# A hybrid attention decoder block on eight cores: shorter query sets swept between longer ones, and projections dealt out against VectorE's time as well as TensorE's columns

## The chip, the cores and the metric

The kernel runs on the 8 cores of one Trainium2 chip. Each core computes half of the query blocks of one of the four sequences in the batch, and no core talks to another. The metric is the device time in microseconds (us) of the slowest core.

## The reference, cut to what matters

One layer of a decoder block over 4 sequences of 4096 tokens behind 16 meta tokens, width 1024. Two attention branches of 16 heads with 64 values each share the normed input u; MLA has low-rank projections and a rotary part, FoX has a forget gate that adds cum[t] - cum[s] to every score.

```python
u = rmsnorm(h, pre_norm_g)
proj = u @ w_in                     # cq, ckv, k_pe, z_mla, fq, fk, fv, f_logit, z_fox, gate_a, gate_b
q  = rmsnorm(cq) @ w_uq ;  kv = rmsnorm(ckv) @ w_ukv          # MLA: 64 + 32 rotary per head
o_mla = causal_attention(q_m, k_m, v_mla, MLA_SCALE)
cum   = cumsum(log_sigmoid(f_logit + b))
o_fox = causal_attention(fq, fk, fv, FOX_SCALE, cum)
y_mla = (o_mla * silu(z_mla)) @ w_br_mla
y_fox = (o_fox * silu(z_fox)) @ w_br_fox
mixed = (sigmoid(gate_a) * y_mla + sigmoid(gate_b) * y_fox) @ w_out
h = h + rmsnorm(mixed, post_norm_g)
```

## The kernel before, in words

Each engine has its program written out by hand, and waits on counting semaphores of the others; nothing but the order of the code decides what runs when.

**Preamble** (to 166 us of the span): the 33 blocks of 128 tokens are normed and transposed into `uT`, the low-rank MLA inputs are computed, and so are most of the projections of the first MLA head pair.

**Attention** (166 to 1802 us): 16 *units*, one for each branch and pair of heads, MLA then FoX for pair 0, then pair 1 and so on (`UNITS`). In a unit, 8 *sets* (M, head) are swept: M is a quarter of the core's 2048 queries (512 of them), and a set with M = 0, 1, 2, 3 has 3, 7, 11 and 15 *groups* of two key blocks, 72 groups in a unit. The order of the sets is the table `SETS`. TensorE computes the scores of a group (L615: 2 x 512 columns into one of two PSUM tiles `ST`), ScalarE its exponentials (L790, into one of four `PT`), GpSimd masks the groups on the diagonal (L1204), and TensorE multiplies by the values (L632: 1024 columns into one of two PSUM tiles `OP`) three groups later (`LAG`). Scores of group n wait for the exponentials of group n - 2. The last three of a set's groups touch the diagonal, two of them with a mask.

**The norm.** After the last value product of a set VectorE divides by the softmax's sum (`vector_norm`, four instructions in a chain: L961, L963, L965, L969), and GpSimd multiplies by silu(z) (L1238). The `OP` tile of the set comes free with the norm, for the set after the next. When both heads of an M are done, SyncE stores the result in `og_rows` (L1344).

**Projections.** Between the groups TensorE works on what the next unit needs ("filler"): for each pair keys (`k`), values (`v`), queries (`q`) and the gate (`z`), each in four *classes* c of the sequence. In an MLA unit the classes 0 to 2 of the same pair's FoX projections are made, in a FoX unit class 3 of its own and all four of the next pair's MLA. A product of 512 columns goes into one of two PSUM tiles `PJ`, in turn, and VectorE takes it out before the tile is used again, by two casts (L823) for k, v and q, two more instructions (L941) for the rotated half of an MLA q, and for z by one instruction (L914) behind ScalarE's tanh (L732). A FoX product runs over eight chunks of `uT` (L564, L569, L573, and L544 for z), an MLA one over one or two of a low-rank input (L550 k, L554 v, L558 q; z as for FoX): as much for VectorE, far less for TensorE. In unit 0 the 17 steps `cum` of the forget gate's running sum come first: two matmuls (L642, L643), a chain of VectorE instructions that splits the sum in three bf16 parts (to L1041), and 13 transposes (L648) whose copies SyncE stores row by row in `tk_rows`.

**The planner** (`attention_plan`) makes one list that all engines' programs walk through, each taking its own items in that order. `filler` gives a unit's projections in order, `columns` their total cost: the columns of each product and 2048 (`COPY_COLS`) for its copy. After each group's score and value, `place` puts in as many matmuls as bring the cost placed so far up to the share of `done` groups in `work` = 69 of 72. A product is cut anywhere, so a group gets a part of one.

**The last unit** (FoX, pair 7) has room left, and takes 8 of the 64 *branch products* (`EARLY_BRANCH`; L588 on the MLA output `OGA`, and L590 for its sigmoid gate, 8 matmuls each, into `PJ` 0 and `PJ` 1; ScalarE's tanh L779 and VectorE's L984 free both tiles). The plan's item `("weights", 8)` tells GpSimd to load the weights of the first twelve products with three pairs of DMAs (`pool_branch_weights`, L1190 and L1191).

**Then** come the other 56 branch products (to 1996 us), the output projection and the stores.

## Time and profile before

| what | us |
|---|---|
| median of 3 runs (lowest to highest) | 2055.34 (2055.21 to 2056.95) |
| time of the profiled execution | 2059.13 |
| span of its slowest core (core 1); the others | 2058.1; 2048.4 to 2055.8 |
| mean granted TensorE clock of the eight cores | 0.960 to 0.964 of full |
| busy: TensorE, ScalarE, VectorE, GpSimd | 1882.7, 1343.7, 934.7, 463.9 |
| chain that ended last: TensorE, VectorE, everything else | 81%, 8%, 11% |

A span runs from a core's first to its last instruction; busy TensorE is time with a matmul under way, at either of its clocks. The chain that ended last is followed back from the last instruction, at each step to what released it: 81% of it are TensorE's own instructions, so what counts is where TensorE is made to wait, and where it runs at the lower clock.

### The profile page before, as it was taken

To read this page: it belongs to the slowest core of one execution; us is meant where nothing else is said; L and a number is where in the kernel's file an instruction comes from. 1 tells how busy PE (TensorE), PEld (TensorE's weight loads), DVE (VectorE), ACT (ScalarE), POOL (GpSimd) and SP (SyncE) were. 2 spreads that over 40 slices of the span, in tenths; PEclk is the share of its full clock that TensorE was granted. 3 is DMA by queue.
4 is the path that set the end of the run, shared out by engine and by line. 5 is a ranking of instruction groups with operands and counts; after the bars stand their busy time and mean duration, and the time that the engine had idled before them with its cause. 6 is when DMAs were issued, how large, how long until landed. Compare 5 with 4: busy or idle time off the path is not lost.

```text
span 2058.1 us, 34616 instructions; the slowest of 8 cores (2048.4 to 2058.1 us)
## 1 busy us (share of the span) xinstructions
PE 1882.7 (91%) x11239; PEld 968.0 (47%) x11239; DVE 934.7 (45%) x1667; ACT 1343.7 (65%) x1569; POOL 463.9 (23%) x735
## 2 busy tenths in 40 slices
PE   2666998999899989999999999999989997999998
PEld 1443554465445535554554455445544653444443
DVE  4565435543554364345534643554355433121127
ACT  3774576877677767776776777677767775711123
POOL 4674112111111112121212121212020212012332
PEclk9897999999899989998999999999989998999999
DMA  5632001000100010001001010101010004054308
GB/s 150 165 110 40 21 5 28 17 6 6 26 17 9 3 29 15 9 7 26 18 6 29 4 20 4 29 4 20 4 29 4 11 15 109 4 136 90 64 15 292
DMA packets 47086, 82.08 MB, mean 40 GB/s; under 512 B 10816, under 2 KB 24640, under 8 KB 46720
## 3 DMA queue, kind: packets, MB, share of 16 engines
q1 hardware_dynamic: 32016, 56.43, 8.8%
q0 software_dynamic: 14896, 23.43, 7.7%
q8 instruction: 96, 1.57, 0.3%
q14 instruction: 78, 0.64, 0.1%
HBM read 85.17 MB, written 18.11 MB: 50 GB/s over the span
## 4 chain that ended last, share of the span: by engine, by line
PE 81%; DVE 8%; issue 4%; ACT 2%; DMA 2%; POOL 2%; SPq 0%; DVEq 0%; ACTq 0%; POOLq 0%
PE ST L615 22%; PE OP L632 22%; PE PJ L569 6%; PE PJ L564 6%; PE PJ L544 5%; DVE REGM L823 4%; PE PJ L573 3%; PE ST L677 2%; PE PJ L679 2%; PE OP L677 2%; PE ST L679 2%; PE PJ L485 2%; PE PJ L558 1%; DVE SM L961 1%; DVE SM L965 1%
## 5 line engine op out<-in xcount | busy, mean ns | idle before, releaser
L790 ACT ACTIVATE PTR<-ST 128x1024 bf16<-128x1024 f32 x1152 | 1153.6, 1024 | 437.9 <-PE ST L615 420.3
L615 PE MATMUL ST<-REGF 68*128 68x512 bf16 (+3 forms) x1344 | 361.3, 362 | 1.2
L632 PE MATMUL OP<-PTR,REGF 128*128 128x512 bf16 (+3 forms) x1344 | 360.3, 362 | 0.7 <-POOL PTR L1204 0.7
L615 PE MATMUL ST<-REGM 128*128 128x512 bf16 (+3 forms) x1344 | 346.6, 351 | 1.7 <-ACT PTR L790 0.6
L632 PE MATMUL OP<-PTR,REGM 128*128 128x512 bf16 (+3 forms) x1344 | 344.9, 350 | 0.0
L823 DVE CAST REGF<-PJ 64x512 bf16<-64x512 f32 (+3 forms) x352 | 187.8, 550 | 322.8 <-PE PJ L569 139.9
L1204 POOL TENSOR_SCALAR_AFFINE_SELECT PTR<-PTR 128x128 bf16<-128x128 bf16 (+1 forms) x256 | 105.0, 410 | 790.6 <-ACT PTR L790 786.6
L823 DVE CAST REGM<-PJ 64x512 bf16<-64x512 f32 (+3 forms) x318 | 168.4, 550 | 69.8 <-PE PJ L558 51.3
L632 PEld LDWEIGHTS OP<-PTR,REGF 128*128 128x128 bf16 x1344 | 128.6, 100 | 138.0 <-issue 22.0
L632 PEld LDWEIGHTS OP<-PTR,REGM 128*128 128x128 bf16 x1344 | 126.6, 98 | 124.9 <-issue 3.0
L615 PEld LDWEIGHTS ST<-REGF 68*128 68x128 bf16 x1344 | 124.3, 101 | 124.2 <-issue 34.1
L615 PEld LDWEIGHTS ST<-REGM 128*128 128x128 bf16 x1344 | 118.9, 98 | 111.3 <-issue 15.1
L961 DVE STREAM_TRANSPOSE SM<-OP 64x512 f32<-64x512 f32 x128 | 91.3, 713 | 148.7 <-PE OP L632 146.4
L569 PE MATMUL PJ<-WT,uT 128*128 128x128 bf16 x2112 | 152.3, 219 | 0.0
L569 PEld LDWEIGHTS PJ<-WT,uT 128*128 128x128 bf16 x2112 | 133.5, 98 | 35.8
L564 PE MATMUL PJ<-uT,WT 128*128 128x512 bf16 (+1 forms) x576 | 145.3, 362 | 0.0
L1238 POOL TENSOR_TENSOR SM<-SM,REGM 64x512 bf16<-64x512 f32 x64 | 74.0, 1156 | 280.0 <-DVE SM L969 279.8
L544 PE MATMUL PJ<-uT,WT 128*128 128x512 bf16 x488 | 133.4, 379 | 0.0
L1238 POOL TENSOR_TENSOR SM<-SM,REGF 64x512 bf16<-64x512 f32 x64 | 73.5, 1149 | 249.1 <-DVE SM L969 249.1
L969 DVE TENSOR_TENSOR SM<-OP,SM 64x512 f32<-64x512 f32 x128 | 88.1, 689 | 20.2 <-DVE SM L965 16.8
L965 DVE STREAM_TRANSPOSE SM<-R 64x512 f32<-64x512 f32 x128 | 90.4, 706 | 13.6 <-DVE R L963 0.2
L485 PE MATMUL PJ<-REGF,uT 128*128 128x176 bf16 (+1 forms) x264 | 50.4, 344 | 46.1 <-ACT uT L710 35.1
(168 smaller groups left out, 1642.7 us busy)
## 6 DMA issues: line engine op xcount, KB each, us to landing
REGF<-xl SPq DMA_DIRECT2D x33, 512.0 KB, 4.0
WT<-w_grp POOLq DMA_DIRECT2D x56, 256.0 KB, 7.0
og_rows<-SM SPq DMA_DIRECT2D x64, 128.0 KB, 1.7
REGM<-xl SPq DMA_DIRECT2D x16, 512.0 KB, 5.1
out<-REGF SPq DMA_DIRECT2D x22, 256.0 KB, 3.0
REGM<-og_rows SPq DMA_DIRECT2D x8, 512.0 KB, 9.0
REGF<-og_rows SPq DMA_DIRECT2D x8, 512.0 KB, 15.3
out<-SM SPq DMA_DIRECT2D x10, 256.0 KB, 3.2
```

Of the source, the lines that this page charges most:

```text
L485: t = te.matmul(PJX[b][:, c0:432], lhsT=uT[:, c, blk * 128:(blk + 1) * 128], rhs=WL[:, c, c0:432], start=(c == 0), stop=(c == 7))
L544: t = te.matmul(out, lhsT=(WZM if p.mla else WF["z"])[:, c, :], rhs=urhs(c, p.i), start=(c == 0), stop=(c == 7))
L564: t = te.matmul(out[:, 0:tn], lhsT=WF["k"][:, c, :], rhs=uT[:, c, t0:t0 + tn], start=(c == 0), stop=(c == 7))
L569: t = te.matmul(out[:, j * 128:(j + 1) * 128], lhsT=uT[:, cc, blk * 128:(blk + 1) * 128], rhs=WF["v"][:, cc, :], start=(cc == 0), stop=(cc ...
L615: t = te.matmul(ST[s][:, bank, at:at + n], lhsT=key_block(G, blk)[0:rows, :], rhs=query_tile(G)[0:rows, G.M * 512 + off:(G.M + 1) * 512], ...
L632: t = te.matmul(OP[G.slot_o][:, off:512], lhsT=value_block(G, blk), rhs=PT[G.n % 4][:, c0:c0 + n], start=(G.first and j == 0), stop=(G.las ...
L790: ae.activation(out=PT[it.n % 4], in_=ST[it.n % 2][:, :, :].rearrange("p a b -> p (a b)"), func=AF.Exp, scale=float(MLA_SCALE if it.mla el ...
L823: ve.tensor_copy(out=out, in_=in_).then_inc(*dve_done.up(*event))
L961: ve.transpose(out=RT[drow, :], in_=OP[G.slot_o][drow, :]).then_inc(*dve_done.up(("rt0",) + key))
L965: ve.transpose(out=RT[drow, :].rearrange("p (b c) -> p b c", c=32), in_=R16[drow, :].unsqueeze(2).broadcast_to([64, 16, 32])).then_inc(*dv ...
L1204: ge.affine_select(out=p, in_=p, pattern=[[0, len(at)], [1, 128]], compare_op=ALU.is_ge, fill=0.0, base=0, channel_multiplier=-1).then_inc ...
L1238: ge.tensor_tensor(out=OGS[slot][orow, :], in0=TMP[orow, :], in1=(SZM if it.mla else SZF)[orow, tok], op=ALU.mult).then_inc(*pool_done.up( ...
```

## The change

It does four things. `COPY_COLS` becomes a table by kind of product (3300 for k and q, 2000 for v, 1640 for z and branch products, 2048 for cum as before). Each norm costs 5600 of the unit's budget (`NORM_COLS`), at the value group after which it stands, so that no filler is placed for a while behind a norm. The sets of all units but the first are swept in a new order, in which the short sets stand between the long ones (unit 0 has an order of its own). And the first branch products of the last unit join its list of filler after group 24 (`BRANCH_AFTER`), with a budget of their own; the item `weights` stays in the list ahead of them. The stores at the end wait for M = 0 and 3 in place of 2 and 3, since the order of the last two sets' buffers is another. No instruction's shape changes, and none is added or removed.

```diff
--- before.py
+++ after.py
@@ -76,11 +76,14 @@
     K_TOK[_c] = [(128 * _b, 512), (128 * _b + 512, 512)]
     V_BLK[_c] = [(_b, 4), (_b + 4, 4)]
 CUM_STEPS = 17
-COPY_COLS = 2048
+COPY_COLS = {"k": 3300, "v": 2000, "q": 3300, "z": 1640, "branch": 1640, "cum": 2048}
+NORM_COLS = 5600
+BRANCH_AFTER = 24
 LAG = 3
 EARLY_BRANCH = 8
 UNITS = [(mla, pair) for pair in range(8) for mla in (True, False)]
-SETS = [(1, 0), (0, 0), (1, 1), (0, 1), (2, 0), (2, 1), (3, 0), (3, 1)]
+SETS_0 = [(1, 0), (0, 0), (1, 1), (0, 1), (2, 0), (3, 0), (2, 1), (3, 1)]
+SETS = [(2, 0), (1, 0), (2, 1), (1, 1), (0, 0), (3, 0), (0, 1), (3, 1)]
 RUNS = [(4 * r, min(4, NB - 4 * r)) for r in range(9)]
 TURNS = NB + 6
 kps_turn = {b0 + n + 4: r for r, (b0, n) in enumerate(RUNS)}
@@ -164,10 +167,10 @@
         out = 0
         for it in items:
             if it[0] == "cum":
-                out += 512 + COPY_COLS
+                out += 512 + COPY_COLS["cum"]
             elif it[0] not in ("weights", "latent_weights"):
                 n, cols = matmuls(Proj(*it, None, None))
-                out += n * cols + COPY_COLS * (2 if it[0] == "q" and it[1] else 1)
+                out += n * cols + COPY_COLS[it[0]] * (2 if it[0] == "q" and it[1] else 1)
         return out
 
     def place(items, budget):
@@ -185,7 +188,7 @@
                         count["b"] += 1
                     plan.append(("cum", (it[1], u)))
                     items.pop(0)
-                    budget -= 512 + COPY_COLS
+                    budget -= 512 + COPY_COLS["cum"]
                     continue
                 p = proj(*it)
                 items[0] = Part(p, 0, matmuls(p)[0])
@@ -194,7 +197,7 @@
             each = matmuls(p)[0] // len(p.uses)
             k = min(end, first + -(-budget // cols), first - first % each + each)
             plan.append(("part", Part(p, first, k)))
-            budget -= (k - first) * cols + (COPY_COLS if k % each == 0 else 0)
+            budget -= (k - first) * cols + (COPY_COLS[p.kind] if k % each == 0 else 0)
             items[0] = Part(p, k, end)
             if k == end:
                 items.pop(0)
@@ -203,7 +206,7 @@
 
     def filler(at):
         mla, pair = UNITS[at]
-        items = []
+        items, held = [], []
         if mla:
             if at == 0:
                 items += of_class(True, 0, 3, "kvqz") + [("latent_weights", 1)]
@@ -222,17 +225,18 @@
                     items.append(("latent_weights", pair + 2))
             else:
                 items += [("weights", 8)]
-                items += [("branch", True, k // 4, k % 4, k) for k in range(EARLY_BRANCH)]
-        return items
+                held += [("branch", True, k // 4, k % 4, k) for k in range(EARLY_BRANCH)]
+        return items, held
 
     late = []
     for at, (mla, pair) in enumerate(UNITS):
         plan.append(("unit", (mla, pair)))
-        items = filler(at)
-        total = columns(items)
+        items, held = filler(at)
+        total = columns(items) + NORM_COLS * len(SETS)
+        later = columns(held)
         work = 72 * 23 // 24
         placed, done = 0, 0
-        for M, head in SETS:
+        for M, head in SETS if at else SETS_0:
             slot_o = count["o"] % 2
             count["o"] += 1
             groups = score_groups(M)
@@ -241,10 +245,15 @@
                 count["n"] += 1
                 plan.append(("score", G))
                 if len(late) == LAG:
-                    plan.append(("value", late.pop(0)))
+                    plan.append(("value", late[0]))
+                    placed += NORM_COLS if late.pop(0).last else 0
                 late.append(G)
                 done += 1
-                budget = min(total, -(-total * done // work)) - placed
+                if done == BRANCH_AFTER:
+                    items += held
+                budget = -(-total * done // work) - placed
+                if done >= BRANCH_AFTER:
+                    budget += later * (done - BRANCH_AFTER) // (work - BRANCH_AFTER)
                 placed += budget - place(items, budget)
         place(items, 1 << 30)
     for G in late:
@@ -1349,7 +1358,7 @@
 
     def sync_outputs_back(which):
         qs.wait_ge(values_done, last_score[which == 0, 7])
-        for M in (2, 3):
+        for M in (0, 3):
             qs.wait_ge(og_saved[M % 2], (which == 0, 7, M))
         for pair in range(8):
             se.dma_start(out=(OGA, OGB)[which][:, pair, :], in_=ogd[which, pair, :, :]).then_inc(*oga_in[which].up(pair, 16))
```

What becomes of the order, at three places. Lines of the kernel after are 9 further down (L823 is L832 there, and so on).

**VectorE's queue, FoX unit of pair 1, where the MLA projections of the next pair begin.** Before: gate z (L914), the norm of a set, two casts of a first k tile and two of a second, the next norm, then a short k tile and a v tile.

```order
L914 SCALAR_TENSOR_TENSOR REGF<-SM,PJ1 128x512
L961 STREAM_TRANSPOSE SM<-OP0 64x512
L963 RECIPROCAL R16<-SM 64x16
L965 STREAM_TRANSPOSE SM<-R16 64x512
L969 TENSOR_TENSOR SM<-OP0,SM 64x512
L823 CAST REGM<-PJ0 64x512 x2
L823 CAST REGM<-PJ1 64x512 x2
L961 STREAM_TRANSPOSE SM<-OP1 64x512
L963 RECIPROCAL R16<-SM 64x16
L965 STREAM_TRANSPOSE SM<-R16 64x512
L969 TENSOR_TENSOR SM<-OP1,SM 64x512
L823 CAST REGM<-PJ0 64x128 x2
```

After the change the same stretch reads:

```order
L923 SCALAR_TENSOR_TENSOR REGF<-SM,PJ1 128x512
L832 CAST REGM<-PJ0 64x512 x2
L832 CAST REGM<-PJ1 64x512 x2
L970 STREAM_TRANSPOSE SM<-OP1 64x512
L972 RECIPROCAL R16<-SM 64x16
L974 STREAM_TRANSPOSE SM<-R16 64x512
L978 TENSOR_TENSOR SM<-OP1,SM 64x512
L832 CAST REGM<-PJ0 64x128 x2
L832 CAST REGM<-PJ1 128x4x64 x2
L832 CAST REGM<-PJ0 128x4x64 x2
L832 CAST REGM<-PJ1 128x64 x2
```

The first norm has moved ahead of this stretch, the two k tiles follow the gate at once, one norm stands behind them, and the three v tiles and a q come before the next.

**VectorE's queue, same unit, the second q product (class 1).** Before: two v tiles, both halves of q (L823, L941), the gate z, and the norm of a set.

```order
L823 CAST REGM<-PJ1 128x4x64 x2
L823 CAST REGM<-PJ0 128x4x64 x2
L823 CAST REGM<-PJ1 64x512 x2
L941 TENSOR_TENSOR REGM<-PJ0,REGM 64x512 x2
L914 SCALAR_TENSOR_TENSOR REGM<-SM,PJ1 128x512
L961 STREAM_TRANSPOSE SM<-OP1 64x512
L963 RECIPROCAL R16<-SM 64x16
L965 STREAM_TRANSPOSE SM<-R16 64x512
L969 TENSOR_TENSOR SM<-OP1,SM 64x512
```

Now:

```order
L970 STREAM_TRANSPOSE SM<-OP1 64x512
L972 RECIPROCAL R16<-SM 64x16
L974 STREAM_TRANSPOSE SM<-R16 64x512
L978 TENSOR_TENSOR SM<-OP1,SM 64x512
L970 STREAM_TRANSPOSE SM<-OP0 64x512
L972 RECIPROCAL R16<-SM 64x16
L974 STREAM_TRANSPOSE SM<-R16 64x512
L978 TENSOR_TENSOR SM<-OP0,SM 64x512
L832 CAST REGM<-PJ1 64x512 x2
L950 TENSOR_TENSOR REGM<-PJ0,REGM 64x512 x2
L923 SCALAR_TENSOR_TENSOR REGM<-SM,PJ1 128x512
```

Two norms, those of M = 1 head 1 and of M = 0 head 0, stand directly after each other and ahead of both halves of q; the v tiles have gone ahead of them.

**GpSimd's and TensorE's queues in the last unit.** GpSimd before, up to the first weights of the branch products (L1204 is a mask, L1238 the product with silu(z)):

```order
L1204 AFFINE_SELECT PTR<-PTR 128x128
L1204 AFFINE_SELECT PTR<-PTR 128x3x128
L1204 AFFINE_SELECT PTR<-PTR 128x128
L1204 AFFINE_SELECT PTR<-PTR 128x3x128
L1238 TENSOR_TENSOR SM<-SM,REGF 64x512
L1190 DMA WT<-w_bra 128x1024
L1191 DMA WT<-w_grp 128x1024
```

GpSimd now:

```order
L1247 TENSOR_TENSOR SM<-SM,REGF 64x512
L1213 AFFINE_SELECT PTR<-PTR 128x128
L1213 AFFINE_SELECT PTR<-PTR 128x3x128
L1247 TENSOR_TENSOR SM<-SM,REGF 64x512
L1213 AFFINE_SELECT PTR<-PTR 128x128
L1213 AFFINE_SELECT PTR<-PTR 128x3x128
L1199 DMA WT<-w_bra 128x1024
L1200 DMA WT<-w_grp 128x1024
L1199 DMA WT<-w_bra 128x1024
```

The loads have moved from behind an L1238 to behind the masks of the group after which TensorE's first branch product stands; the third L1238 of the unit is ahead of them in both. TensorE before, from the last gate matmuls (L590) of one branch product to the next product:

```order
L632 MATMUL OP0<-PTR,REGF 128x512 x2
L590 MATMUL PJ1<-uT,WT 128x512 x3
L615 MATMUL ST0<-REGF 128x512 x2
L632 MATMUL OP0<-PTR,REGF 128x512 x2
L615 MATMUL ST1<-REGF 128x512 x2
L632 MATMUL OP0<-PTR,REGF 128x512 x2
L588 MATMUL PJ0<-REGM,WT 128x512 x3
L615 MATMUL ST0<-REGF 128x512 x2
L632 MATMUL OP0<-PTR,REGF 128x512 x2
```

TensorE now, at the third and fourth product:

```order
L599 MATMUL PJ1<-uT,WT 128x512 x5
L624 MATMUL ST0<-REGF 128x512 x2
L641 MATMUL OP1<-PTR,REGF 128x512 x2
L599 MATMUL PJ1<-uT,WT 128x512
L597 MATMUL PJ0<-REGM,WT 128x512 x2
L624 MATMUL ST1<-REGF 128x512 x2
L641 MATMUL OP1<-PTR,REGF 128x512 x2
L597 MATMUL PJ0<-REGM,WT 128x512 x6
L624 MATMUL ST0<-REGF 128x512 x2
```

Between two branch products a whole group without filler stood; now the next product begins right behind the last, or after one group's scores and values.

## Rows read from the trace of the kernel before

**Rows 1.** Windows, core 1: (x) is a count of instructions; PEclk 1.00 is 2.4 GHz
```profile
core 1: us, PE busy (x) PEld busy (x) DVE busy (x) ACT busy (x) POOL busy (x), PEclk, DMA share, GB/s
166.50:297.00 130.50, 112.54 (x704) 58.28 (x704) 59.35 (x106) 77.88 (x79) 28.38 (x35) 0.91 0.13 25
...
495.00:693.00 198.00, 189.77 (x1163) 98.49 (x1162) 95.11 (x168) 147.46 (x153) 35.62 (x56) 0.97 0.07 15
...
1683.00:1802.00 119.00, 105.89 (x569) 51.10 (x569) 30.40 (x51) 77.58 (x82) 19.41 (x31) 0.94 0.22 54
```

**Rows 2.** Waits of TensorE, 495 to 693 us: total us, times, longest
```profile
PE PJ L554 <- DVE REGM L823: 4.5, 5, 1.9
PE PJ L550 <- DVE REGM L823: 1.9, 1, 1.9
PE PJ L558 <- DVE REGM L823: 1.5, 1, 1.5
```

**Rows 3.** Timeline of TensorE: start, length, instruction, count, [idle ahead, releaser]
```profile
521.68 0.38 PE L544 MATMUL PJ<-uT,WT 128*128 128x512 bf16 x1
...
525.53 0.60 PE L632 MATMUL OP<-PTR,REGF 128*128 128x384 bf16 x4
528.02 0.22 PE L550 MATMUL PJ<-REGM,WT 128*128 128x128 bf16 x1 [1.90 <-DVE REGM L823]
...
586.88 0.59 PE L558 MATMUL PJ<-REGM,WT 128*128 128x512 bf16 x2 [1.52 <-DVE REGM L823]
```

**Rows 4.** Timeline of VectorE, same stretch
```profile
523.17 0.69 DVE L914 SCALAR_TENSOR_TENSOR REGF<-SM,PJ 128x512 bf16<-128x512 f32 x1 [4.80 <-ACT SM L732]
523.78 0.70 DVE L961 STREAM_TRANSPOSE SM<-OP 64x512 f32<-64x512 f32 x1
...
526.47 2.85 DVE L823 CAST REGM<-PJ 64x512 bf16<-64x512 f32 x4
```

**Rows 5.** Instruction groups of VectorE by form, 480 to 678 us
```profile
L823 DVE CAST REGM<-PJ 128x256 bf16<-128x256 f32 x16 | 5.8, 415 | 0.2
```

**Rows 6.** Windows around two falls of the clock and after them
```profile
529.10:539.34 10.24, 8.85 (x29) 3.46 (x29) 5.01 (x13) 4.91 (x5) 1.97 (x3) 0.50 0.72 116
...
552.99:556.40 3.41, 3.35 (x12) 1.40 (x12) 1.75 (x5) 1.97 (x2) 0.00 (x0) 0.51 0.02 5
556.40:668.00 111.60, 108.84 (x721) 58.79 (x720) 54.75 (x97) 86.47 (x89) 19.76 (x31) 1.00 0.06 12
```

**Rows 7.** Waits of TensorE in unit 0, 166.5 to 272 us
```profile
PE PJ L648 <- DVE REGF L1041: 7.0, 1, 7.0
PE PJ L642 <- DVE REGF L1001: 5.3, 1, 5.3
PE PJ L648 <- DVE REGF L823: 4.9, 3, 2.7
```

**Rows 8.** Timeline of VectorE in unit 0
```profile
218.35 0.42 DVE L823 COPY REGF<-PJ 64x512 bf16<-64x512 bf16 x1 [3.36 <-DMA tk_rows<-REGF]
```

**Rows 9.** Timeline of TensorE, end of a unit
```profile
492.15 0.59 PE L632 MATMUL OP<-PTR,REGM 128*128 128x512 bf16 x2
492.88 0.59 PE L615 MATMUL ST<-REGM 128*128 128x512 bf16 x3
```

**Rows 10.** Timeline of TensorE, last pair
```profile
1724.99 1.01 PE L588 MATMUL PJ<-REGM,WT 128*128 128x512 bf16 x2 [12.12 <-DMA WT<-w_grp]
...
1733.98 0.81 PE L590 MATMUL PJ<-uT,WT 128*128 128x512 bf16 x3
...
1736.47 0.81 PE L588 MATMUL PJ<-REGM,WT 128*128 128x512 bf16 x3
```

**Rows 11.** Timeline of GpSimd, last pair
```profile
1713.25 1.15 POOL L1238 TENSOR_TENSOR SM<-SM,REGF 64x512 bf16<-64x512 f32 x1 [1.54 <-DVE SM L969]
...
1714.94 0.55 POOL L1191 DMA_DIRECT2D WT<-w_grp  x1
```

**Rows 12.** The page, costliest groups: count, busy us, mean ns, idle before
```profile
L790 ACT ACTIVATE PTR<-ST 128x1024 bf16<-128x1024 f32 x1152 | 1153.6, 1024 | 437.9 <-PE ST L615 420.3
```

## The prediction

> **What bounds the kernel now.** I read the stages first. From 166.5 to 297 us lies unit 0, then come seven periods of 198.0 us, each a FoX unit and the next pair's MLA unit, then the last FoX unit to 1802 [rows 1] (one period is shown). In a period TensorE is busy for 189.8 of 198.0 us, while VectorE has 95.1 and ScalarE 147.5: TensorE is the bound, and only its idle and slow time can be won. Next, whom it waits for: in a period 7.9 us for VectorE's casts of MLA products (4.5 + 1.9 + 1.5) [rows 2]. The timelines show why. Both `PJ` tiles are full when a norm comes. VectorE starts it at 523.78, has the casts of the two k tiles behind it at 526.47, four in 2.85 us [rows 4]; TensorE is ready at 526.1 and gets its tile at 528.02 [rows 3]. An MLA k product takes 0.2 us of TensorE and 1.42 of VectorE, and the planner charges both as 2048 columns for every kind.
>
> Last the clock. Behind these waits it was granted at 0.50, the 1.2 GHz level, for 10.24 us, and behind a second one for 3.41 [rows 6]: 13.65 us in which half the work is done, 6.8 us lost. The single wait of 1.52 us at 586.88 [rows 3] was followed by no fall; that window has 1.00 throughout [rows 6]. So a period holds 7.9 + 6.8 = 14.7 us that other placing could save, 103 in seven. Unit 0 waits 17.2 us [rows 7], the last unit 12.1 for weights [rows 10].
>
> **The change, part by part.** My unit of account: a matmul of 512 columns takes 0.216 us (three start 0.65 apart and end, rows 10), a group's scores and values four, 0.87 us. VectorE: a norm 2.69 us (523.78 to 526.47), a k tile or half a q 1.42 (2.85 for two) [rows 4], a v tile 2 x 0.42 [rows 5]; the gate's instruction ends 1.9 us after its last matmul (521.68 + 0.22 to 523.78) [rows 3, 4]. The check of this account: before, k number two ends at 524.2, the short k is due two groups later at 526.0, its tile is free when the first two casts end at 526.47 + 1.42 = 527.9: 1.9 us of wait, as the trace has.
>
> *FoX units after the change.* At the first place shown, the k tiles are now ahead of the norm. With 0 at the second k's end: casts to 1.4, norm 1.75 to 4.4, the short k due at 2.6, v at 3.5 and 4.6: tiles are free but for 0.1 us. The wait of 1.9 and its follower are gone. Further on the norms are still in the way:
> - after gate z of class 0 (0 at its end): VectorE ends it at 1.9 and the norm at 4.6, two k casts at 6.0 and 7.45; v is due in group 36 at 4.8 and waits 1.3, the next v 0.3;
> - the second q product (second place shown): its first half is cast behind two norms, and the gate that needs the tile waits 1.1;
> - v tiles of class 2: 0.3 and 0.35; the first value product of the last set, for the norm of the set before the last, which has a gate and a k tile ahead of it: 0.9; last q: 0.55; small ones 0.15.
>
> Together 5.0. In MLA units only two `OP` tiles come 0.3 late each, behind the norms of the three-group sets, as these norms have a cast of 1.42 ahead: 0.6. So 5.6 us instead of 7.9, **2.3 gained**.
>
> *The clock.* The waits left are at most 1.3 us with 0.3 behind, below the 1.52 that had no fall and the 1.90 that had one [rows 3, 6]. I take one fall of 3.4 us in three or four periods, 0.5 us, so **6.3 gained**. The bounds: 6.8 gained (no fall), and nothing (as many as now).
>
> *ScalarE.* Behind norms there are now two to six groups without filler. TensorE needs 0.87 us for one, and the trace has, in a run of four at a unit's end, one score 0.30 us late (due 492.58, came 492.88) [rows 9]. There are some 11 runs of three or more in a period, two before. Between none (two `ST` tiles buffer two groups, and a cast wait also gives ScalarE time) and 11 x 0.30 = 3.3, I take **0.5 lost**: most runs have no tanh ahead.
>
> A period then gains 2.3 + 6.3 - 0.5 = 8.1, seven **57 us**.
>
> *Unit 0.* The running sum's first step now stands ahead of a norm on VectorE, not behind it, and one group more stands between the sum and its first transpose. At most that gives the norm's 2.7 and the group's 0.87, at least nothing; I take 1.6. The 4.9 us behind copies [rows 7] come from stores in `tk_rows` that VectorE waits for (3.36 us at 218.35 [rows 8]): SyncE issues them in order, behind a store of `og_rows` that waits for a norm and GpSimd. The change puts a pause of two groups behind these norms, so I take 4.0 of the 4.9, and with the cold clock behind them 8.5 in all; 3 to 12. The 7.0 us of the chain stay.
>
> *The last unit.* The first branch product is later, but its weights are too: they are item and neighbour in the same list. Before, GpSimd came to them after an L1238 of 1713.25, and issued the first gate weights at 1714.94; 9.9 us later TensorE went on [rows 10, 11]. Now they stand behind a mask that waits for the exponentials of the very group after which the product is due. Exponentials take 1.02 us [rows 12] and end some 1.2 after the scores, the mask 0.5 later, the second DMA is issued 0.6 after that, and 9.9 to land; the product is due 0.43 after the scores: 11.8 us of wait in place of 12.1. I count **0**, and the cold clock behind it stays. The Trainium skill (DMA: Bandwidth & Descriptors, the anatomy of a DMA on the GpSimd path) fits a transfer with 2.0 us + bytes / 436e3; two of 256 KB would land 3.2 us after their issue, and this sum would be 6.7 us lower. Six issued together took 9.9, and they are six again; the measurement is what I use.
>
> Between branch products a group without filler is gone. Before, the next product came 1.84 us after the last gate matmul's end (1733.98 + 0.65 to 1736.47) [rows 10], with two groups, 1.74, between: 0.1 of wait. With one group between it is 0.9 or so (five times, once 1.2), with none 1.85 (once): **6 us lost**. The spread of class 3 over 35 groups leaves runs without filler: 1 us. A fall of the clock by these: 1.5 us. Together 8.5 lost; 3 to 12.
>
> **Sum.** -57 - 8.5 + 8.5 = -57. The profiled execution took 2059.1, 3.8 above the median shown; it would be 2002, and the median 2055.3 - 57 = **1998 us**. The stages after 1802 us are untouched. A measurement of this kernel tells from no change what differs by over 0.2%, 4 us.
>
> **Rivals.**
> 1. *Nearly all waits go.* Wherever ScalarE slows TensorE a little, VectorE catches up, and my 5.6 shrinks to 2 with no clock fall: 5.9 + 6.8 - 0.5 = 12.2 a period, 85; unit 0 -9, last unit +5: **1966**. For it: small delays were all added up as if none hid another. Against: the q behind two norms does not move.
> 2. *The waits only move.* The casts are as many and the norms as long; if waits cluster to 7 or 8 us and the clock falls about as often, a period gains 0 to 3, unit 0 gives 5, the last unit takes 9: **2040**. For it: three of my waits come within two groups of another. Against: the 1.9 us wait is the one behind which the clock fell, and its cause is gone.
> 3. *Slower, by the clock.* A period has 16 norms, and behind each a run of groups without filler in which TensorE waits a little for exponentials. If the clock falls to 1.2 GHz in such runs, each fall of 3.4 us costs 1.7. The change gains 2.3 - 0.5 = 1.8 without the clock, one fall's worth, and now there are four (13.65 us): from six falls a period on it is slower. With one at every norm, 16 x 1.7 - 6.8 - 1.8 = 18.6 a period, 130: **2185**; with eight, **2090**. Against: the run of four at 492 and the one at the next unit's end are followed by no fall (third row) [rows 6].
> 4. *The late branch products do what they seem to be for,* and the weights are there in time: 12.1 of wait and 2.9 of cold clock less than forecast: **1983**. Against: the order at the third place.
>
> Beside the third: the Trainium skill (TensorE: Matmul & The Clock Gate, "A second HAM failure mode: psum-queue depth-cycling") says that frequent micro-idles between matmul groups that cycle through PSUM banks make the clock swing between its two levels. By that rule this change, which makes more and shorter waits, is a loss.
>
> **How the numbers follow.** Forecast 0.56 (1975 to 2025), the first rival 0.15, the second 0.18, the third 0.05, the fourth 0.06. Of the second, a tenth lies within 4 us of no change, and a little slower than that by my bounds (period +0, unit 0 +3, last unit -12): same 0.03, slower 0.07, faster 0.90. The range of **1968 to 2030** holds the forecast, the fourth, half of the first and a third of the second.
>
> **What would show it.** In the profile after: a period near 190 us; TensorE's waits for casts 4 to 6 us in it, none over 1.4; the clock at 1.00 in most periods; a single wait of 11 to 13 us at the first branch product (L597), and 5 to 7 us in short waits at L597; the 7.0 us chain wait still in unit 0. I am wrong if waits behind norms still reach 1.9 us and the clock falls behind them (second rival), or if clock falls follow the norms (third).

## The result, and the profile after

| | before | after |
|---|---|---|
| device time, median of 4 runs each (lowest to highest), us | 2056.14 (2055.21 to 2059.78) | 2028.08 (2027.79 to 2029.13) |
| ratio, with its 95% interval | | 0.9861 (0.9844 to 0.9878) |
| profiled execution, and span of its slowest core | 2059.13, 2058.1 (core 1) | 2028.22, 2027.2 (core 4) |
| unit 0 | 132.1 | 125.3 |
| seven periods together | 1384.8 | 1350.8 |
| a FoX unit, an MLA unit in them | 102.6, 95.2 | 94.1, 98.8 |
| last unit | 115.5 | 124.2 |
| preamble, stages after the branch products | 164.5, 62.9 | 166.2, 63.2 |

The change is 28 us faster, 1.4%, where 57 were forecast; 2028 is still inside the stated range, near its slow end of 2030. All times and ratios here are of executions in which neither die of the chip fell into a second, slower state at a lower clock. The lower rows are stage lengths, each the median over the eight cores, from the first score matmul of a stage to that of the next. The branch products behind the last unit take 193.4 us in both. The preamble differs by up to 7 us from core to core within one profile, and nothing in it was changed. The forecast's three items were -8.5 (unit 0), -57 (the periods) and +8.5 (the last unit); measured are -6.8, -34.0 and +8.7. (With 1.7 and 0.3 us more in the preamble and at the end that is 30.1 gained by the stages' medians, 30.9 by the two profiled executions, 28.1 by the median times.) So most of the error lies in the seven periods, 4.9 us gained in each where 8.1 were forecast, and they must be read piece by piece.

The windows of the profile after, on core 4, answer to [rows 1] and [rows 6]: unit 0, one period (FoX from 488, MLA from 582), all seven periods, the last unit, and the fall of the clock in it.

```profile
169.00:295.00 126.00, 110.26 (x698) 58.09 (x711) 59.12 (x107) 78.32 (x81) 27.85 (x36) 0.93 0.13 26
488.00:681.00 193.00, 184.92 (x1141) 95.56 (x1162) 94.53 (x168) 146.65 (x153) 35.69 (x56) 1.00 0.07 15
295.00:1692.00 1397.00, 1339.35 (x8241) 690.19 (x8398) 677.50 (x1203) 1065.05 (x1102) 256.19 (x402) 1.00 0.08 17
1646.00:1771.00 125.00, 108.30 (x559) 50.72 (x571) 30.59 (x51) 76.74 (x82) 19.48 (x31) 0.95 0.18 51
1692.40:1702.60 10.20, 4.09 (x10) 1.59 (x12) 0.00 (x0) 0.58 (x1) 2.75 (x6) 0.50 0.84 153
```

The period is down to 193.0 us and the granted clock is 1.00 over all seven, 2.4 GHz, on every core. Before, core 1 had 10.2 and 3.4 us at 0.50 in six of the seven and twice 3.4 in the first. (21 of the 1162 matmul records of the period are missing, so its TensorE busy time isn't set against that of before.) What TensorE waits for in this period, to hold against [rows 2]:

```profile
PE PJ L563 <- DVE REGM L832: 1.8, 3, 0.9
PE OP L641 <- POOL PTR L1213: 1.4, 1, 1.4
PE PJ L553 <- DVE REGM L832: 1.3, 1, 1.3
PE ST L624 <- ACT PTR L799: 0.9, 3, 0.3
PE OP L641 <- DVE SM L978: 0.7, 3, 0.4
PE PJ L567 <- DVE REGM L832: 0.3, 1, 0.3
PE ST L624 <- issue: 0.2, 1, 0.2
```

VectorE's share is 1.8 + 1.3 + 0.7 + 0.3 = 4.1 us, before 7.9. Two releasers are new: ScalarE's exponentials (L799), and GpSimd's mask (L1213), which is nowhere in the forecast. The wait for the mask is in the timeline of TensorE after, at the start of the MLA unit:

```profile
585.34 0.59 PE L624 MATMUL ST<-REGM 128*128 128x512 bf16 x2
587.32 0.60 PE L641 MATMUL OP<-PTR,REGF 128*128 128x384 bf16 x4 [1.39 <-POOL PTR L1213]
587.75 0.60 PE L624 MATMUL ST<-REGM 128*128 128x512 bf16 x2
588.18 0.59 PE L641 MATMUL OP<-PTR,REGM 128*128 128x512 bf16 x2
588.61 0.59 PE L624 MATMUL ST<-REGM 128*128 128x512 bf16 x2
589.04 0.59 PE L641 MATMUL OP<-PTR,REGM 128*128 128x512 bf16 x2
589.94 0.59 PE L624 MATMUL ST<-REGM 128*128 128x512 bf16 x2 [0.30 <-ACT PTR L799]
```

GpSimd's timeline says why the mask is late:

```profile
581.30 0.29 POOL L1213 TENSOR_SCALAR_AFFINE_SELECT PTR<-PTR 128x128 bf16<-128x128 bf16 x1 [7.99 <-ACT PTR L799]
581.93 0.60 POOL L1180 DMA_DIRECT2D WT<-w_ukv  x1 [0.33 <-issue]
582.52 0.55 POOL L1181 DMA_DIRECT2D WT<-w_uq  x1
585.55 0.37 POOL L1188 TENSOR_SCALAR WT<-WT 128x64 bf16<-128x64 bf16 x1 [2.49 <-PE PJ L573]
586.03 0.59 POOL L1174 DMA_DIRECT2D WT<-w_grp  x1
586.63 0.54 POOL L1213 TENSOR_SCALAR_AFFINE_SELECT PTR<-PTR 128x384 bf16<-128x384 bf16 x1
```

Between the last two masks of the unit stand the loads of MLA's latent weights (the plan's item `latent_weights`), and GpSimd waits 2.49 us for them to land before it turns a sign in them (L1188). The row names a matmul as the releaser, but the program waits there for its own DMA. Before, the item stood behind both masks, after group 72; now it comes after group 70. The cause is a line of the diff that I passed over, `min(total, ...)` gone from the budget. The item costs nothing, and `place` takes it only while the budget is above zero. Before, the capped budget was zero once all filler was placed, and the item was left for the last `place`, behind group 72. Now the budget goes on rising after group 69 of 72, and the item is taken with the next group.

The longest of VectorE's waits, from its own timeline and TensorE's:

```profile
540.73 0.71 DVE L970 STREAM_TRANSPOSE SM<-OP 64x512 f32<-64x512 f32 x1 [1.44 <-PE OP L641]
...
543.66 0.72 DVE L970 STREAM_TRANSPOSE SM<-OP 64x512 f32<-64x512 f32 x1 [0.20 <-PE OP L641]
...
546.26 1.40 DVE L832 CAST REGM<-PJ 64x512 bf16<-64x512 f32 x2
```

```profile
547.80 1.02 PE L553 MATMUL PJ<-uT,WT 128*128 128x512 bf16 x4 [1.26 <-DVE REGM L832]
```

These are the two norms one behind the other that the prediction named, with q behind both: 1.26 us, forecast 1.1.

Waits in unit 0 [rows 7], and then in the last unit:

```profile
PE PJ L657 <- DVE REGF L1050: 6.1, 1, 6.1
PE ST L624 <- ACT PTR L799: 4.7, 4, 2.9
PE PJ L657 <- DVE REGF L832: 2.6, 2, 1.6
...
PE PJ L651 <- DVE REGF L1010: 0.3, 1, 0.3
```

```profile
PE PJ L597 <- DMA WT<-w_grp: 8.1, 1, 8.1
PE PJ L597 <- DVE REGM L993: 6.2, 6, 2.0
```

The 8.1 us end when the first pair of weights has landed; GpSimd's issue of its second half and TensorE's product behind it:

```profile
1692.49 0.55 POOL L1200 DMA_DIRECT2D WT<-w_grp  x1
1698.29 1.87 PE L597 MATMUL PJ<-REGM,WT 128*128 128x512 bf16 x4 [8.07 <-DMA WT<-w_grp]
```

**An account of TensorE's time.** The list of waits leaves out gaps under some 0.2 us, so I worked out a second one from the matmul records of the seven periods. From the time between the starts of one matmul and of the next I take away what the first one's columns need at 2.4 GHz (512 columns: 0.216 us); half of a stretch at the lower clock goes to the clock, and the rest to the kind of the later matmul. (A gap of just one matmul is a missing record.) us in a period, mean of seven, slowest core; "value" holds waits for masks and for norms:

| kernel | clock | filler | score | value |
|---|---|---|---|---|
| before | 6.3 | 8.8 | 1.3 | 0.1 |
| after | 0 | 4.8 | 4.8 | 2.5 |
| e1 | 0 | 4.7 | 4.4 | 1.3 |
| e2 | 0 | 5.1 | 0.3 | 3.4 |
| e3 | 0 | 2.5 | 4.5 | 1.4 |
| e4 | 3.9 | 5.8 | 1.6 | 1.9 |
| e10 | 2.4 | 5.4 | 1.8 | 1.8 |
| e11 | 3.2 | 6.5 | 1.7 | 1.4 |
| e8 | 0 | 2.5 | 2.8 | 0.1 |

From before to after 6.3 + 4.0 are gained, 3.5 + 2.4 lost: 4.4 of the 4.9 us. The largest loss stands in the column "score": 3.5 us, where 0.5 were forecast.

### The profile page after: what moved, and what is told of

The parts are those of the page before. It is cut to its first block, busy times and chain, and to the rows that moved or that the text cites. A ratio compares the mean times of both kernels' runs of the same rounds, so it can differ in the third digit from the quotient of the medians.

```text
span 2027.2 us, 34376 instructions; the slowest of 8 cores (2018.4 to 2027.2 us)
## 1 busy us (share of the span) xinstructions
PE 1853.0 (91%) x11033; PEld 949.7 (47%) x11239; DVE 931.0 (46%) x1667; ACT 1338.1 (66%) x1569; POOL 462.6 (23%) x735
## 4 chain that ended last, share of the span: by engine, by line
PE 74%; DVE 9%; issue 5%; ACT 4%; DMA 4%; POOL 2%; DVEq 0%; SPq 0%; ACTq 0%; POOLq 0%; another core or an unknown queue 0%
PE ST L624 20%; PE OP L641 19%; PE PJ L578 6%; PE PJ L573 5%; PE PJ L553 5%; DVE REGM L832 3%; PE PJ L582 3%; PE ST L688 2%; PE PJ L688 2%; PE OP L686 2%; PE ST L686 2%; ACT PTR L799 2%; PE PJ L494 2%; DVE SM L970 1%; DVE SM L974 1%
## 5 line engine op out<-in xcount | busy, mean ns | idle before, releaser
L799 ACT ACTIVATE PTR<-ST 128x1024 bf16<-128x1024 f32 x1152 | 1148.7, 1023 | 402.1 <-PE ST L624 382.5
L832 DVE CAST REGF<-PJ 64x512 bf16<-64x512 f32 (+3 forms) x352 | 187.9, 551 | 455.1 <-PE PJ L573 186.7
L624 PE MATMUL ST<-REGF 68*128 68x512 bf16 (+3 forms) x1344 | 344.5, 349 | 4.8 <-ACT PTR L799 1.3
L641 PE MATMUL OP<-PTR,REGF 128*128 128x512 bf16 (+3 forms) x1277 | 329.2, 347 | 15.0 <-POOL PTR L1213 8.6
L624 PE MATMUL ST<-REGM 128*128 128x512 bf16 (+3 forms) x1272 | 329.7, 349 | 14.2 <-ACT PTR L799 8.0
L641 PE MATMUL OP<-PTR,REGM 128*128 128x512 bf16 (+3 forms) x1317 | 338.6, 349 | 3.4 <-DVE SM L978 2.5
L1213 POOL TENSOR_SCALAR_AFFINE_SELECT PTR<-PTR 128x128 bf16<-128x128 bf16 (+1 forms) x256 | 104.1, 407 | 756.0 <-ACT PTR L799 750.8
L641 PEld LDWEIGHTS OP<-PTR,REGF 128*128 128x128 bf16 x1344 | 124.0, 97 | 140.3 <-issue 19.8
L624 PEld LDWEIGHTS ST<-REGF 68*128 68x128 bf16 x1344 | 117.5, 97 | 131.4 <-issue 42.1
L832 DVE CAST REGM<-PJ 64x512 bf16<-64x512 f32 (+3 forms) x318 | 167.0, 550 | 19.9 <-PE PJ L567 10.2
L578 PE MATMUL PJ<-WT,uT 128*128 128x128 bf16 x2112 | 144.8, 219 | 0.0
L573 PE MATMUL PJ<-uT,WT 128*128 128x512 bf16 (+1 forms) x572 | 136.7, 361 | 1.0 <-DVE REGF L832 0.5
L553 PE MATMUL PJ<-uT,WT 128*128 128x512 bf16 x488 | 128.5, 379 | 9.1 <-DVE REGM L832 9.1
```

The source lines that it names most:

```text
L553: t = te.matmul(out, lhsT=(WZM if p.mla else WF["z"])[:, c, :], rhs=urhs(c, p.i), start=(c == 0), stop=(c == 7))
L573: t = te.matmul(out[:, 0:tn], lhsT=WF["k"][:, c, :], rhs=uT[:, c, t0:t0 + tn], start=(c == 0), stop=(c == 7))
L578: t = te.matmul(out[:, j * 128:(j + 1) * 128], lhsT=uT[:, cc, blk * 128:(blk + 1) * 128], rhs=WF["v"][:, cc, :], start=(cc == 0), stop=(cc ...
L624: t = te.matmul(ST[s][:, bank, at:at + n], lhsT=key_block(G, blk)[0:rows, :], rhs=query_tile(G)[0:rows, G.M * 512 + off:(G.M + 1) * 512], ...
L641: t = te.matmul(OP[G.slot_o][:, off:512], lhsT=value_block(G, blk), rhs=PT[G.n % 4][:, c0:c0 + n], start=(G.first and j == 0), stop=(G.las ...
L799: ae.activation(out=PT[it.n % 4], in_=ST[it.n % 2][:, :, :].rearrange("p a b -> p (a b)"), func=AF.Exp, scale=float(MLA_SCALE if it.mla el ...
```

## The experiments

Every kernel is an edit of the kernel after. Times are medians, ratios are to the kernel before, run beside it on the same chip, so a ratio and a time can differ by some us in what they say of two kernels. Unit lengths are medians over the eight cores.

| kernel | us | ratio (interval) | unit 0 | FoX, MLA | period | last unit |
|---|---|---|---|---|---|---|
| after | 2028.08 | 0.9861 (0.9844 to 0.9878) | 125.3 | 94.1, 98.8 | 193.0 | 124.2 |
| e1_latent_last | 2020.18 | 0.9808 (0.9777 to 0.9838) | 123.5 | 94.1, 97.7 | 191.8 | 124.5 |
| e2_half_exp | 2002.14 | 0.9714 (0.9690 to 0.9738) | 123.6 | 93.0, 97.2 | 190.2 | 119.9 |
| e3_sets_old | 1999.72 | 0.9705 (0.9679 to 0.9730) | 123.5 | 91.5, 98.2 | 189.7 | 119.0 |
| e4_costs_old | 2045.56 | 0.9928 (0.9908 to 0.9947) | 132.0 | 97.2, 97.1 | 194.3 | 124.7 |
| e5_norm_fox | 2013.62 | 0.9782 (0.9766 to 0.9797) | 123.7 | 94.1, 97.0 | 191.2 | 124.5 |
| e6_branch_unheld | 2023.74 | 0.9832 (0.9814 to 0.9850) | 123.4 | 94.1, 98.9 | 193.0 | 121.0 |
| e7_weights_early | 2014.57 | 0.9785 (0.9767 to 0.9803) | 123.6 | 94.1, 98.9 | 193.0 | 114.4 |
| e8_best | 1972.53 | 0.9583 (0.9565 to 0.9600) | 124.1 | 91.5, 95.3 | 186.9 | 114.9 |
| e9_branch_cost | 1969.13 | 0.9571 (0.9555 to 0.9588) | 124.9 | 91.5, 95.3 | 186.9 | 111.3 |
| e10_copy_new_order | 2035.93 | 0.9903 (0.9879 to 0.9927) | 134.0 | 95.7, 96.7 | 192.4 | 128.2 |
| e11_copy_old_order | 2038.76 | 0.9920 (0.9890 to 0.9949) | 133.8 | 96.3, 96.7 | 193.3 | 124.0 |

**e1_latent_last: the latent weights behind the masks.**

```diff
-                if pair < 6:
-                    items.append(("latent_weights", pair + 2))
...
         place(items, 1 << 30)
+        if not mla and pair < 6:
+            plan.append(("latent_weights", pair + 2))
```

> The item that loads the next pair's low-rank weights stands behind the last group of each FoX unit again, as before the change; all else is the changed kernel. Theory (GpSimd waits for those DMAs to land with a mask queued behind, and TensorE waits for the mask): the 1.4 us wait of a value product for a mask at the start of each MLA unit goes; MLA units take 97.4 us in place of 99.0 (six of them), FoX units stay at 94.1, the whole 9 us less than the changed kernel, ratio to before 0.982. Rival (the mask is late for another reason, as the norm's product on GpSimd): the wait stays, 0.986.

The wait for the mask is gone; the MLA unit falls from 98.8 to 97.7 us, the period by 1.2. GpSimd's timeline now has both masks ahead of the loads, and the same wait behind them, where nothing needs it:

```profile
577.58 0.29 POOL L1213 TENSOR_SCALAR_AFFINE_SELECT PTR<-PTR 128x128 bf16<-128x128 bf16 x1 [7.99 <-ACT PTR L799]
579.20 0.52 POOL L1213 TENSOR_SCALAR_AFFINE_SELECT PTR<-PTR 128x384 bf16<-128x384 bf16 x1 [1.33 <-ACT PTR L799]
579.83 0.60 POOL L1180 DMA_DIRECT2D WT<-w_ukv  x1
580.42 0.55 POOL L1181 DMA_DIRECT2D WT<-w_uq  x1
583.52 0.37 POOL L1188 TENSOR_SCALAR WT<-WT 128x64 bf16<-128x64 bf16 x1 [2.55 <-DMA WT<-w_uq]
```

With the `min` put back instead, and nothing else changed, the plan is item for item that of e1. So e1 is the change without this one edit: 1.2 us a period is its price.

**e2_half_exp: half the exponentials.** From the ninth group on ScalarE takes the exponentials of the first 512 of a group's 1024 columns and leaves the others out.

```diff
-                ae.activation(out=PT[it.n % 4], in_=ST[it.n % 2][:, :, :].rearrange("p a b -> p (a b)"), func=AF.Exp,
+                short = it.n >= 8
+                ae.activation(out=PT[it.n % 4][:, 0:512] if short else PT[it.n % 4], in_=ST[it.n % 2][:, 0, :] if short else ST[it.n % 2][:, :, :].rearrange("p a b -> p (a b)"), func=AF.Exp,
```

> The changed kernel with exponentials of 512 of a group's 1024 columns from group 8 on (the other half of the tile keeps old values, so the attention is wrong); nothing else is left out. Theory (behind norms, groups without filler are bound by ScalarE): all of TensorE's waits for exponentials go, some 2 us in a FoX unit and 2.2 in an MLA unit; FoX 92, MLA 96.8 with the mask wait still in; 4 us a period and 30 in all less than the changed kernel, ratio 0.971. Rival (the time that MLA units lost against before is the set order, by PSUM tiles that wait for norms): MLA units stay at 98 to 99 us.

The score column falls from 4.8 to 0.3, the period by 2.8: part comes back as longer waits of values for norms (2.5 to 3.4), since nothing holds TensorE back any more. So ScalarE is the limit in the groups without filler, as expected. ScalarE's timeline in the kernel after, over a pause behind a norm of the MLA unit, and TensorE's scores in it:

```profile
611.76 3.85 ACT L799 ACTIVATE PTR<-ST 128x1024 bf16<-128x1024 f32 x4 [0.71 <-PE ST L624]
```

```profile
611.02 0.59 PE L624 MATMUL ST<-REGM 128*128 128x512 bf16 x2
...
611.88 0.59 PE L624 MATMUL ST<-REGM 128*128 128x512 bf16 x2
...
612.93 0.59 PE L624 MATMUL ST<-REGM 128*128 128x512 bf16 x2
...
613.85 0.59 PE L624 MATMUL ST<-REGM 128*128 128x512 bf16 x2
```

Four exponentials back to back take 0.96 us each, TensorE needs 0.87 for a group: the scores start 0.86, 1.05 and 0.92 apart. So a pause isn't free: in it ScalarE is the bound, here by 0.1 to 0.2 us in two of three groups.

**e3_sets_old: the set order of before, all else new.**

```diff
-SETS = [(2, 0), (1, 0), (2, 1), (1, 1), (0, 0), (3, 0), (0, 1), (3, 1)]
+SETS = [(1, 0), (0, 0), (1, 1), (0, 1), (2, 0), (2, 1), (3, 0), (3, 1)]
...
-        for M in (0, 3):
+        for M in (2, 3):
```

> The changed kernel with the old order of the sets in units 1 to 15; new costs stay. Theory (the costs take the casts apart from norms, the order spreads the norms): four norms now fall in the first 20 groups and push the filler behind; cast waits 4 to 8 us in a FoX unit, longer runs bound by ScalarE; 5 to 15 us slower than the changed kernel, ratio 0.989 to 0.994. Rival (the order brings nothing, the costs do it all): the same as the changed kernel, 0.986.

A miss: the new order was expected to be worth 5 to 15 us, and the kernel is 28 us faster without it. The FoX unit takes 91.5 us, not 94.1, the last unit 119.0, not 124.2 (its weights are waited for 2.7 us, not 8.1). This is all that TensorE is listed to wait for in a FoX unit of e3, 484.8 to 576.4 us:

```profile
PE PJ L563 <- DVE REGM L832: 1.4, 3, 1.0
PE ST L624 <- ACT PTR L799: 0.2, 1, 0.2
```

The 1.3 behind the two norms, the 0.4 for an `OP` tile and the 0.3 at q are absent. In the old order no two norms stand directly ahead of a q's two halves.

**e4_costs_old: new order, the costs of before.**

```diff
-COPY_COLS = {"k": 3300, "v": 2000, "q": 3300, "z": 1640, "branch": 1640, "cum": 2048}
-NORM_COLS = 5600
+COPY_COLS = {"k": 2048, "v": 2048, "q": 2048, "z": 2048, "branch": 2048, "cum": 2048}
+NORM_COLS = 0
```

> The changed kernel with 2048 columns for every copy and nothing for a norm; the new order of the sets stays. Theory: the casts meet the norms again, cast waits of 7 us or more in a FoX unit, among them ones of 1.9, the clock falls behind these for 7 us a period; MLA units without ScalarE's runs return to 95.5; a ratio of 0.995 to 1.005. Rival (the new order alone spreads the norms enough): cast waits under 5 us and no fall of the clock, so that this is faster than the changed kernel, 0.975 to 0.98.

Cast waits of up to 2.3 us and the falls of the clock are back (3.9 us a period), unit 0 is at 132.0 as before. The ratio, 0.9928, is just below the stretch named, the cast waits are 6.0 us in the period read and not 7, and MLA units take 97.1 us and not 95.5: one reason is the mask, which TensorE waits for by 2.9 us in that period and 11.8 in all seven (7.6 in the kernel after).

**e5_norm_fox: no charge for norms in the MLA units after unit 0.**

```diff
-        total = columns(items) + NORM_COLS * len(SETS)
+        norm_cols = NORM_COLS if at == 0 or not mla else 0
+        total = columns(items) + norm_cols * len(SETS)
...
-                    placed += NORM_COLS if late.pop(0).last else 0
+                    placed += norm_cols if late.pop(0).last else 0
```

> The changed kernel, but in the MLA units 1 to 7 a norm costs the budget nothing; unit 0 and the FoX units are as in the changed kernel. Theory (MLA units had no wait for a cast before, so the pause behind their norms only makes TensorE wait for ScalarE, 2.6 us of score waits and part of 1.8 us of value waits in a period): MLA units 95.5 to 97 us in place of 99.0, FoX units within 0.3 of 94.1; 14 to 24 us less in all than the changed kernel, ratio 0.975 to 0.979. Rival (the pause is what keeps VectorE's casts from holding TensorE in MLA units too): cast waits of 1 us or more appear in the MLA units and they stay over 98.

The MLA unit falls to 97.0, and no cast wait appears in it. Of all that was listed for it only this is left (575.6 to 672.5 us), the mask of e1, so the charge bought nothing there and cost 1.8 us:

```profile
PE OP L642 <- POOL PTR L1214: 1.4, 1, 1.4
```

**e6_branch_unheld: the branch products in the filler list from the start.**

```diff
-                held += [("branch", True, k // 4, k % 4, k) for k in range(EARLY_BRANCH)]
+                items += [("branch", True, k // 4, k % 4, k) for k in range(EARLY_BRANCH)]
```

> The changed kernel with the branch products of the last unit in its list of filler from the start, as before the change. Theory (the wait for the weights comes with the item wherever it stands, and the spread of class 3 over half of the unit cost ScalarE time): the first branch product still waits 8 to 12 us for its weights; the short waits at branch products stay near 5 us (they come from the low cost of a branch product, not from where the first stands); the last unit takes 120 to 125 us, the same as the changed kernel's 124.8 within 4, ratio 0.984 to 0.987. Rival (starting late is what shortens the wait from 12.1 to 8.1): the wait is back at 12 and the unit over 126.

The last unit falls by 3.2 us to 121.0; the products behind each other are waited for as before (6.2 us), and the weights by 6.5 us, where 8 to 12 were expected: 5.0 to 7.0 by core, against 7.1 to 9.6 with the products held back. So holding them back was a loss, but a small one, and part of it is this wait. The rival, 12 us of wait and over 126 us, is out.

**e7_weights_early: the first product's weights ahead of the unit's filler, the other two products' behind it.**

```diff
-                items += [("weights", 8)]
+                items = [("weights", 8)] + items + [("weights", 9)]
...
-                for at in range(3):
+                for at in ((0,), (1, 2))[it - 8]:
```

> The changed kernel with the first pair of branch weights loaded at the start of the last unit, the two others where all three were. Theory (the wait is the landing time of DMAs that are issued when the product is due): TensorE's 8.1 us wait for the weights is gone, and with it most of the low clock in the last unit (10.2 + 3.4 us); the unit takes 113 to 116 us in place of 124.8, ratio 0.981. Rival (the products wait for the reload of the attention output, or for the second pair of weights): another wait of 5 us or more takes its place.

There is no wait for weights, and the fall of the clock that began in it (6.8 or 10.2 us by core) is gone; one of 3.4 us later in the unit is left on six of the eight cores. The last unit takes 114.4, 9.8 us less.

**e8_best: e1, e3, e5 and e7 together.**

> Old order of the sets in units 1 to 15, the new costs with norms charged in FoX units and unit 0 alone, the low-rank weights last in a FoX unit, the first branch weights early. If the single effects add: FoX units 91.5 us, MLA units 95.5, the last unit 113 to 116; 1970 to 1978 us by a before of 2056, ratio 0.958 to 0.963. If MLA units with bunched norms need the charge, they stay over 97 and the ratio is over 0.967.

The periods are 186.9 us. Singly, e1, e3 and e5 took 1.2, 3.3 and 1.8 off 193.0, which makes 186.7: the three effects add up. They are not all that can be won, since the account still has 2.8 us of score waits in a period. This is the list of one whole period of e8 (476.8 to 663.6 us):

```profile
PE PJ L564 <- DVE REGM L833: 1.4, 3, 1.0
PE ST L625 <- ACT PTR L800: 0.2, 1, 0.2
```

**e9_branch_cost: e8 with `"branch": 3700`.**

> The kernel e8_best with a branch product's copy charged 3700 columns, not 1640, so that a group without filler, or one with a short rest, stands between most branch products again. Theory (the 6.8 us of short waits at the branch products come from the low charge, which lets the next product begin before VectorE's last step on the previous one): these waits fall from 6.8 us (seven) to under 2.5, the last unit shortens from 115.8 to 111 to 113 us, the rest stays; time 1968 to 1971 us, ratio to before 0.956 to 0.958. Rival (the time is only shifted to the run of groups without filler at the unit's end and to longer filler in the groups before, so that exponentials or masks are waited for instead): the waits at branch products fall, and the last unit stays at 114 to 117.

The short waits behind branch products fall from 6.8 us (seven) to 3.6 (five), and the last unit from 114.9 to 111.3, on every one of the eight cores; the waits did not fall below 2.5 as expected, the unit's length and the time are as the theory had it. Part of the unit's gain is the clock: four of the eight cores of e8 have a fall of 3.4 us in this unit, none of e9 has. The intervals of the two ratios overlap, so it is the unit that shows the gain. It has the lowest time here.

```profile
PE PJ L598 <- DVE REGM L994: 3.6, 5, 0.9
PE OP L642 <- POOL PTR L1214: 0.9, 2, 0.6
```

**e10_copy_new_order and e11_copy_old_order: `NORM_COLS = 0`,** in the new and in the old set order.

> The changed kernel (new order of the sets, copy costs by kind) with NORM_COLS 0: no pause of filler behind norms. Theory (the charge for norms is what clears the casts from behind norms in FoX units, and costs score waits in MLA units): MLA units shorten from 99.0 to 96 to 97 us (the mask that waits behind GpSimd's latent weight loads is still there), FoX units lengthen from 94.1 to 96 to 98 as v and q casts stand behind norms again, the clock falls in some periods; time 2025 to 2045 us. Rival (the copy table alone does the work and the charge only costs): FoX units stay at 94 to 95, no falls, and the time is near 2010 us.

> The changed kernel with the set order of before and NORM_COLS 0, so that of the planner only the copy costs by kind are new (besides the later branch products). Same theory as for the kernel with the new order: against e3_sets_old (2001.8 us, FoX 91.5, MLA 98.2) the MLA units shorten to 95 to 97 us and the FoX units lengthen to 94 to 98 with some falls of the clock; time 2005 to 2030 us. Rival (the copy table alone does the work): FoX units stay at 91 to 92, and the time is 1985 to 1992 us.

The time of e10 lies where the theory had it, its FoX units 0.3 us below the stretch named; e11 is 9 us slower than its range's end, though FoX and MLA units are in theirs. Its range was worked out from the periods and left out that without the charge unit 0 takes 10 us more and the last unit 5 more. In unit 0 of e10 the chain and the running sum's first matmul are waited for again:

```profile
PE PJ L657 <- DVE REGF L1050: 10.5, 1, 10.5
PE PJ L651 <- DVE REGF L1010: 5.3, 1, 5.3
```

With these two the planner's parts can be set beside each other; lengths of a period:

| | costs of before | copy costs by kind | and the charge for norms |
|---|---|---|---|
| old set order | 197.8 (before) | 193.3 (e11) | 189.7 (e3) |
| new set order | 194.3 (e4) | 192.4 (e10) | 193.0 (after) |

The parts work against each other. With the costs of before, the new order gains 3.5 us; in the old order the copy costs gain 4.5, in the new one 1.9. (All but the kernel before also lack the `min`, so the 3.5 and the 4.5 are what is left after its loss: 11.8 us of waits for the mask over the seven periods in e4, 7.8 in e11.) The charge gains 3.6 in the old order and loses 0.6 in the new one; the new order gains 0.9 without the charge and loses 3.3 with it. The account says where: in both orders the charge adds about 3 us of score waits (1.7 to 4.5 and 1.8 to 4.8) and ends the falls of the clock, but it takes 4.0 us of filler waits away in the old order (6.5 to 2.5) and only 0.6 in the new one (5.4 to 4.8). In the periods read there, e10's wait of 2.2 us goes, and the 1.3 for the q behind two norms comes (0.2 in e10).

## Why the prediction missed, step by step

- **Clock, 6.3 gained a period: right,** the last digits by luck. No period has a fall. I took 6.8 for what there was to gain and left 0.5 for falls that would stay; the mean of the seven periods before was 6.3, and nothing stayed.
- **Casts and `OP` tiles, 7.9 down to 5.6: somewhat too dear.** The list has 4.1. In the finer account filler falls by 4.0, and values waiting for norms rise by 1.2 (2.4 less the mask's 1.2, by e1): 2.8 gained, forecast 2.3.
- **ScalarE, 0.5 lost in bounds of 0 and 3.3: the step that failed.** Scores wait 3.5 us more, past the dear end. The price of 0.30 for a run of groups without filler was about right. What was wrong is that most runs would cost nothing, and their number: the plan has 16 of three groups or more in a period, not 11. By the account they cost 0.28 us each on average, 4.5 of the column's 4.8 us; in the period from 488 us, 15 of the 16 have 0.18 to 0.77 us and one has 0.01, while the runs of one or two groups cost 0.3 us all together. With exponentials at 0.96 us in a row against 0.87, TensorE is held once the two `ST` tiles are used up, without a tanh (0.24 us a run) as well as with one (0.41). e2 and e5 bear it out: with half the load the column falls to 0.3, and without the pauses in MLA units it is 3.3.
- **The mask behind the latent weights: not seen.** 1.2 us a period. The steps followed VectorE's queue, and GpSimd's only in the last unit; the `min` that left the budget was in the diff and in no step.
- Together: ScalarE 3.0 and the mask 1.2 us short, less 0.5 forecast too little for the casts, is 3.7, where a period fell 3.2 short; the account leaves 0.5 open.
- **Unit 0, 8.5 gained: 6.8.** The 5.3 of the running sum's first matmul is 0.3 now, the copies' 4.9 is 2.6 (I took away 4.0), the chain's 7.0 is 6.1. New are 4.7 us for exponentials. So the total came near by other terms than mine. It also varies: in the eight profiles whose unit 0 is that of the change it takes 123.4 to 125.3 us, which is 6.8 to 8.7 gained.
- **Last unit, 8.5 lost: 8.7,** but by other terms on the core that I read. The weights are waited for 8.1 us (7.1 to 9.6 by core), not 11.8: the first pair landed 5.8 us after its second issue (1692.49 to the product at 1698.29), not 9.9 (by the rows that was 10.05, 1714.94 to 1724.99). The core before, with 12.1, was the longest of 7.5 to 12.1. The median core waits 7.3 us instead of 8.3. The Trainium skill's fit for such a load (DMA: Bandwidth & Descriptors, the anatomy of a DMA on the GpSimd path), with which this sum came out 6.7 us lower, would have made the wait 5.1, an estimate; the measured 8.1 lies between that and my 11.8. The short waits at branch products, 6.0 forecast, are 6.2. For the clock I had 1.5 us more; five of the eight cores have a second fall of 3.4 us. What the rest is made of is open.
- **Rivals.** The first needed casts down to 2 us, and they are at 4.1. The second is nearest in time (2040; its own terms add up to anything from 2038 to 2059), but by another mechanism: the cast waits halved and the clock stayed up, and what ate the gain were ScalarE and GpSimd. The fourth is out, the weights are late. The third, slower by the clock, is out: there are more and shorter waits than before and not one fall in seven periods. Beside it stood the Trainium skill (TensorE: Matmul & The Clock Gate, "A second HAM failure mode: psum-queue depth-cycling"), by whose rule frequent short idles between groups that cycle through PSUM banks make the clock swing; the trace disagrees for the waits of this kernel, 1.00 from 295 to 1692 us with single waits of up to 1.4 us.
- The new set order loses 28 us beside the new costs. The prediction costed the change as one list and never its parts against each other, so it couldn't see this.

## What to carry to other kernels

When work is moved to relieve one engine, compute the rate of the engine that is left as partner in the emptied stretch: a pause that is to help VectorE has a price where ScalarE is slower than TensorE in it, here 0.96 against 0.87 us. Count the pauses in the plan, and give each the price that the trace shows for one. Pause only where the trace has a wait that it removes; the MLA unit of the period shown had none before. And look through every queue for what moves by a side effect: a load with a wait behind it came two groups earlier because a cap was dropped, and cost 1.2 us a period.

## What the hardware showed that I had not expected

- The clock takes more short waits than I gave it. In the kernel after it stays at 1.00 through seven periods. In e10 a single wait of 2.23 us is followed by 6.8 us at 0.50, the 1.2 GHz level, and the clock is back after that:

```profile
575.30 1.01 PE L567 MATMUL PJ<-REGM,WT 128*128 128x512 bf16 x2 [2.23 <-DVE REGM L832]
```

```profile
575.20:582.00 6.80, 6.70 (x16) 2.34 (x17) 3.27 (x6) 2.46 (x3) 0.53 (x1) 0.50 0.06 19
582.00:586.00 4.00, 4.00 (x20) 1.79 (x19) 0.10 (x1) 2.66 (x3) 0.00 (x0) 1.00 0.00 0
```

- Six weight loads issued together landed their first pair after 5.8 us on one core of this profile and after 10.05 on one of the profile before; by core the wait for the same loads differs by 2.5 to 4.6 us within one execution. A wait on a DMA read from one core is one sample.
